# Group norm of the second recurrence by tile, in one phase with the output projection

**Trace summary.** The page is one execution under the profiler, slowest core; times in us unless marked ns, Lnnn a source line. Parts: engine busy times, 40 slices in busy tenths (PEclk is TensorE's granted clock), DMA queues, the critical chain, the costliest instruction groups (busy, mean ns, idle before and its releaser), DMA issues. The chain is left out here.

```text
span 3650.4 us, 46841 instructions
## 1 busy us (share of the span) xinstructions
PE 3290.5 (90%) x16986; PEld 2337.0 (64%) x16986; DVE 1665.0 (46%) x4166; ACT 708.0 (19%) x1578; POOL 601.1 (16%) x516
## 2 busy tenths in 40 slices
PE   8999769999989998998998988887899989888877
PEld 7887548888867887886787533343368874334433
DVE  2113442111136543111344877777614448777775
ACT  2100221101112111100141222222201322222222
POOL 0000000000000000000001444544300015444442
PEclk9999769999999998999999998999999999999999
DMA  4343003434422102444235999999943369999998
GB/s 180 147 153 130 1 1 136 154 136 152 151 102 94 47 4 104 149 172 153 104 139 214 421 422 422 422 422 421 385 164 116 127 262 420 421 422 422 422 421 338
DMA packets 113624, 827.95 MB, mean 227 GB/s; under 512 B 12528, under 2 KB 14064, under 8 KB 15120
## 3 DMA queue, kind: packets, MB, share of 16 engines
q0 software_dynamic: 73728, 536.90, 35.4%
q1 hardware_dynamic: 37184, 273.59, 20.0%
q10 hardware_dynamic: 2576, 15.59, 1.3%
HBM read 824.99 MB, written 1.05 MB: 226 GB/s over the span
## 5 line engine op out<-in xcount | busy, mean ns | idle before, releaser
L2638 PE MATMUL psum_all<-expert_rows,const_sb 128*128 128x512 f32 x2048 | 960.6, 626 | 187.6 <-ACT const_sb L2550 184.0
L2237 POOL DMA_INDIRECT expert_rows<-in_peer_uv_dram,head_experts x512 | 600.9, 1174 | 3004.8 <-issue 2089.1
L2638 PEld LDWEIGHTS psum_all<-expert_rows,const_sb 128*128 128x128 f32 x2048 | 400.4, 200 | 730.1 <-issue 468.6
L278 PE MATMUL psum_all<-xn,weight_ring 128*128 128x272 f32 (+1 forms) x3200 | 731.7, 392 | 9.4 <-DVEq L368 9.4
L2389 DVE CUSTOM_DVE_ANT_0 expert_rows<-expert_rows,xn 128x1024 f32<-128x1024 f32 x512 | 617.0, 1223 | 262.6 <-DMA expert_rows<-in_peer_uv_dram,head_experts 258.5
L278 PEld LDWEIGHTS psum_all<-xn,weight_ring 128*128 128x128 f32 x3200 | 612.4, 191 | 127.4 <-DMA weight_ring<-in_ffn_in_dram 9.3
L278 PE MATMUL psum_all<-hidden,weight_ring 128*128 128x272 f32 (+1 forms) x1408 | 318.6, 389 | 0.0
L278 PEld LDWEIGHTS psum_all<-hidden,weight_ring 128*128 128x128 f32 x1408 | 267.5, 190 | 50.5
L1893 PE MATMUL psum_all<-x,weight_ring 128*128 128x256 f32 x1024 | 228.6, 381 | 0.0
L2550 ACT ACTIVATE const_sb<-cst,head_weights 128x128 f32<-128x128 f32 x496 | 158.6, 390 | 324.8 <-DVE head_weights L2400 296.3
L1893 PEld LDWEIGHTS psum_all<-x,weight_ring 128*128 128x128 f32 x1024 | 191.7, 190 | 28.8 <-issue 3.5
(11 more groups left out here) (494 smaller groups left out, 3229.8 us busy)
## 6 DMA issues: line engine op xcount, KB each, us to landing
weight_ring<-in_ffn_in_dram SPq DMA_DIRECT2D x88, 1024.0 KB, 4.8
weight_ring<-in_w_in_dram SPq DMA_DIRECT2D x48, 1024.0 KB, 4.9
weight_ring<-in_ffn_out_dram SPq DMA_DIRECT2D x32, 1408.0 KB, 6.1
weight_ring<-in_hyb_in_dram SPq DMA_DIRECT2D x12, 1024.0 KB, 4.8
weight_ring<-in_peer_q_dram SPq DMA_DIRECT2D x12, 1024.0 KB
expert_rows<-in_w_v_dram ACTq DMA_DIRECT2D x8, 1024.0 KB
weight_ring<-in_br_attn_dram SPq DMA_DIRECT2D x8, 1024.0 KB, 6.9
weight_ring<-in_br_lru_dram SPq DMA_DIRECT2D x8, 1024.0 KB, 5.8
```

Of the source, the lines that this page charges most:

```text
L278: mm = pe.matmul(banks[s * halves + h], wt[:, h, k, :], rhs[:, k, :], start=(k == 0), stop=(k == ktiles - 1))
L2237: pool.indirect_dma_start(out=rows[:, j, :], out_offset=None, in_=a["peer_uv"], in_offset=bass.IndirectOffsetOnAxis(ap=idx[:, n, j:j + 1], ...
L2638: mm = pe.matmul(sums(n, half), diag[:, j, :], rows[:, j, D + half * 512:D + (half + 1) * 512], start=False, stop=last and j == TOPK - 1)
```

**Starting point.**

| what | value |
|---|---|
| median of 3 runs | 3652.09 us (3648.63 to 3654.5) |
| the profiled execution, its own time | 3652.24 us |
| span of its profile | 3650.4 us |
| granted TensorE clock, mean | 0.952 |
| TensorE (PE) busy | 3290.5 us, 90% |
| VectorE (DVE) busy | 1665.0 us, 46% |
| ScalarE (ACT) busy | 708.0 us, 19% |

**Reference program.**

```python
# y: (B, L, H, N); mean and variance over the 64 features of a head
y = (y - mean(y)) / sqrt(var(y) + 64e-5)
y = y.reshape(B, L, D) * ln_w + ln_b
bonus = sum(r_h * k_h * r_k, axis=-1) * v_h      # sum over the 64 features
h = h + ((y + bonus.reshape(B, L, D)) * g) @ w_o
```

**Patch.** The group norm and the output projection become one phase. Centring, squaring and the head sums go tile by tile. The product with `ln_w` is taken together with the gate, ahead of the scaling by the inverse root, and `(bonus + ln_b) * gate` is formed in the input stage, in `take_bonus`, so that behind the spreading each tile gets one product and one sum. The projection waits for each tile by `y_ready`. The row sums go to bank 0 in place of bank 7.

```diff
--- before.py
+++ after.py
@@ -1205,6 +1205,10 @@
 
                             dve.wait_ge(S.rk_sums, m + 1)
                             dve.tensor_tensor(bonus[:, m, :], side_bank(RK_SUM + m), v[:, m, 0:T], ALU.mult).then_inc(S.rk_read, 1)
+                            dve.wait_ge(S.side_read, GATE_OUT + m + 1)
+                            dve.wait_ge(S.rk_read, m + 1)
+                            step(dve.scalar_tensor_tensor(out=bonus[:, m, :], in0=bonus[:, m, :], scalar=vec(vcs, "ln_b", m, 1), in1=gate[:, m, :],
+                                                          op0=ALU.add, op1=ALU.mult))
 
                         norm_dve(dve, S, step, norm.rs[:, :])
                         gain = vec(vcs, "mix_norm", KD, KD)
@@ -1608,59 +1612,56 @@
                 tail_banks = [b[:, 0:T - META] for b in psum]
                 sq = sb("rw_sq", [P, KD, T - META], c3)
                 inverse = sb("rw_inverse", [RWKV_H, T - META], c3)[:, :]
-                with phase(nc, "sums", "centred", "y_squares", "variances", "y_root", "y_inverse", "y_spread") as (block, S):
+                with phase(nc, *NEXT_NORM, "sums", "centred", "y_squares", "variances", "y_root", "y_inverse", "y_spread", "y_ready", "tile_ready", "bank_free",
+                           shared=w.landed[(g + 3) % 2]) as (block, S):
+                    @block.sync
+                    def _(sp):
+                        load_rest(sp, g + 3, KD // 2, S.tile_ready, 2)
+
                     @block.tensor
                     def _(pe):
                         for m in range(KD):
                             pe.matmul(tail_banks[m], ones64, yt[:, m, tail], start=True, stop=True).then_inc(S.sums, 1)
-                        pe.wait_ge(S.y_squares, 1)
-                        head_sums(pe, cst, sq, KD, 2, tail_banks[7], S.variances)
+                        rows = 2 * KD
+                        for m in range(KD):
+                            pe.wait_ge(S.y_squares, m + 1)
+                            mm = pe.matmul(tail_banks[0][0:rows, :], const("pick_two", first=rows - 2 * (m + 1), n=rows), sq[:, m, :], start=(m == 0), stop=(m == KD - 1))
+                        mm.then_inc(S.variances, 1)
                         pe.wait_ge(S.y_inverse, 1)
                         for m in range(KD):
                             spread_head(pe, cst, inverse, m, 2, tail_banks[m]).then_inc(S.y_spread, 1)
+                        gemm_pe(pe, w, (g + 3) % 2, KD // 2, 2, yt[:, :, tail], tail_banks[0:4], S.tile_ready, S.bank_free, hidden=S.y_ready)
 
                     @block.scalar
                     def _(act):
-                        act.wait_ge(S.centred, 1)
-                        act.activation(sq[:, :, :], yt[:, :, tail], ACT.Square).then_inc(S.y_squares, 1)
+                        for m in range(KD):
+                            act.wait_ge(S.centred, m + 1)
+                            act.activation(sq[:, m, :], yt[:, m, tail], ACT.Square).then_inc(S.y_squares, 1)
                         act.wait_ge(S.variances, 1)
-                        act.activation(inverse, tail_banks[7][0:RWKV_H, :], ACT.Sqrt, bias=GN_EPS, scale=1.0 / RWKV_N).then_inc(S.y_root, 1)
+                        act.activation(inverse, tail_banks[0][0:RWKV_H, :], ACT.Sqrt, bias=GN_EPS, scale=1.0 / RWKV_N).then_inc(S.y_root, 1)
+                        squares_act(act, S, S.bank_free, 4, tail)
 
                     @block.vector
                     def _(dve):
                         step = Steps(dve, S.dve_step)
-                        dve.wait_ge(S.sums, KD)
+                        dve.sem_inc(S.bank_free, 4)
+                        dve.sem_inc(S.y_ready, 2)
                         for m in range(KD):
-                            last = dve.scalar_tensor_tensor(out=yt[:, m, tail], in0=tail_banks[m], scalar=-1.0 / RWKV_N, in1=yt[:, m, tail], op0=ALU.mult, op1=ALU.add)
-                        last.then_inc(S.centred, 1)
+                            dve.wait_ge(S.sums, m + 1)
+                            dve.scalar_tensor_tensor(out=yt[:, m, tail], in0=tail_banks[m], scalar=-1.0 / RWKV_N, in1=yt[:, m, tail],
+                                                     op0=ALU.mult, op1=ALU.add).then_inc(S.centred, 1)
+                        for m in range(KD):
+                            dve.wait_ge(S.y_squares, m + 1)
+                            dve.wait_ge(S.centred, m + 1)
+                            last = dve.scalar_tensor_tensor(out=yt[:, m, tail], in0=yt[:, m, tail], scalar=vec(vcs, "ln_w", m, 1), in1=gate[:, m, tail],
+                                                            op0=ALU.mult, op1=ALU.mult)
+                        step(last)
                         dve.wait_ge(S.y_root, 1)
                         dve.reciprocal(inverse, inverse).then_inc(S.y_inverse, 1)
                         for m in range(KD):
                             dve.wait_ge(S.y_spread, m + 1)
-                            last = dve.scalar_tensor_tensor(out=yt[:, m, tail], in0=yt[:, m, tail], scalar=vec(vcs, "ln_w", m, 1), in1=tail_banks[m],
-                                                            op0=ALU.mult, op1=ALU.mult)
-                        step(last)
-                        for m in range(KD):
-                            last = dve.scalar_tensor_tensor(out=yt[:, m, tail], in0=yt[:, m, tail], scalar=vec(vcs, "ln_b", m, 1), in1=bonus[:, m, tail],
-                                                            op0=ALU.add, op1=ALU.add)
-                        step(last)
-                        step(dve.tensor_tensor(yt[:, :, tail], yt[:, :, tail], gate[:, :, tail], ALU.mult))
-                with phase(nc, *NEXT_NORM, "tile_ready", "bank_free", shared=w.landed[(g + 3) % 2]) as (block, S):
-                    @block.sync
-                    def _(sp):
-                        load_rest(sp, g + 3, KD // 2, S.tile_ready, 2)
-
-                    @block.tensor
-                    def _(pe):
-                        gemm_pe(pe, w, (g + 3) % 2, KD // 2, 2, yt[:, :, tail], tail_banks[0:4], S.tile_ready, S.bank_free)
-
-                    @block.scalar
-                    def _(act):
-                        squares_act(act, S, S.bank_free, 4, tail)
-
-                    @block.vector
-                    def _(dve):
-                        dve.sem_inc(S.bank_free, 4)
+                            step(dve.tensor_tensor(yt[:, m, tail], yt[:, m, tail], tail_banks[m], ALU.mult))
+                            dve.tensor_tensor(yt[:, m, tail], yt[:, m, tail], bonus[:, m, tail], ALU.add).then_inc(S.y_ready, 1)
                         add_back(dve, S, 1.0, tail_banks[0:4], S.tile_ready, S.bank_free, tail, vec(vcs, "ffn_norm", 3 * KD, KD))
 
     ffn(0, 0, whole, vec(vcs, "mix_norm", 0, KD))
```

More of the change, by code:

```diff
@@ L1610, in rwkv @@
                 inverse = sb("rw_inverse", [RWKV_H, T - META], c3)[:, :]
-                with phase(nc, "sums", "centred", "y_squares", "variances", "y_root", "y_inverse", "y_spread") as (block, S):
-                    @block.tensor
-                    def _(pe):
-                        for m in range(KD):
-                            pe.matmul(tail_banks[m], ones64, yt[:, m, tail], start=True, stop=True).then_inc(S.sums, 1)
-                        pe.wait_ge(S.y_squares, 1)
-                        head_sums(pe, cst, sq, KD, 2, tail_banks[7], S.variances)
-                        pe.wait_ge(S.y_inverse, 1)
-                        for m in range(KD):
-                            spread_head(pe, cst, inverse, m, 2, tail_banks[m]).then_inc(S.y_spread, 1)
-                    @block.scalar
-                    def _(act):
-                        act.wait_ge(S.centred, 1)
-                        act.activation(sq[:, :, :], yt[:, :, tail], ACT.Square).then_inc(S.y_squares, 1)
-                        act.wait_ge(S.variances, 1)
-                        act.activation(inverse, tail_banks[7][0:RWKV_H, :], ACT.Sqrt, bias=GN_EPS, scale=1.0 / RWKV_N).then_inc(S.y_root, 1)
-                    @block.vector
-                    def _(dve):
-                        step = Steps(dve, S.dve_step)
-                        dve.wait_ge(S.sums, KD)
-                        for m in range(KD):
-                            last = dve.scalar_tensor_tensor(out=yt[:, m, tail], in0=tail_banks[m], scalar=-1.0 / RWKV_N, in1=yt[:, m, tail], op0=ALU.mult, op1=ALU.add)
-                        last.then_inc(S.centred, 1)
[L1636 to L1639, removed]
-                            last = dve.scalar_tensor_tensor(out=yt[:, m, tail], in0=yt[:, m, tail], scalar=vec(vcs, "ln_w", m, 1), in1=tail_banks[m],
-                                                            op0=ALU.mult, op1=ALU.mult)
-                        step(last)
-                        for m in range(KD):
-                            last = dve.scalar_tensor_tensor(out=yt[:, m, tail], in0=yt[:, m, tail], scalar=vec(vcs, "ln_b", m, 1), in1=bonus[:, m, tail],
-                                                            op0=ALU.add, op1=ALU.add)
```

(31 more changed lines are left out.)

**After the run.** About level: a run takes 0.45% less time than it did.

| | before | after |
|---|---|---|
| median of 6 runs each | 3650.47 us (3648.05 to 3654.94) | 3634.23 us (3629.41 to 3641.8) |
| ratio | | 0.9955, 95% interval 0.9941 to 0.9968 |
| span of the profile | 3650.4 us | 3629.1 us |
| mean granted clock | 0.952 | 0.957 |
| TensorE busy | 3290.5 us | 3278.9 us |

The kernel became faster by 16.2 us; 10.6 were forecast, with 5.1 to 16.1 as the range (3652.1, the median of the first three runs of the kernel before, less 3641.5, 3647 and 3636). The two spans differ by 21.3 us, of which 9.8 lie ahead of the group norm: its first matmul starts at 1344.03 in place of 1353.79, in code that the change all but leaves alone. So the stretch is compared by itself: from the first matmul of the head means to the last of the output projection.

The account below looks back on a forecast made before the run. Around the change TensorE has the work or waits for it. Gains of 4.5 + 6.5 - 1.0 = 10 us, plus 0.5 counted for the clock, gave 3641.5 us, range 3636 to 3647.

Parts of the forecast that it names:

- 4.5 us ahead of the head sums: TensorE's idle 4.8 us before the head sums shrink to about 0.3, as centring and squaring by tile run under the sums.
- 6.5 ahead of the projection: TensorE's idle 7.0 us before the output projection become about 0.5, as the projection takes its inputs tile by tile.
- 0.8 us of waits by tile: Idle time expected to remain in the stretch: about 0.3 us ahead of the head sums and about 0.5 ahead of the projection.
- the clock's term: Means, spreading and projection's start: with fewer gaps the granted clock may rise earlier, worth up to 3 us, counted as 0.5.
- The product moved under the head sums: Group norm: the new product with norm weight and gate, 8 x 0.48 us, runs under head sums of 6.0 us.
- the idle time at the reciprocal: Group norm, between head sums and spreading: TensorE's gap of 2.2 us stays.
- The input stage's price: Eight added operations of about 0.5 us; most find VectorE waiting, the last two delay the recurrence by 1.0 us.
- VectorE behind the spreading: Each tile costs VectorE a product and a sum, about 0.95 us with their semaphore, against 0.9 us of spreading.
- The forecast's way to a slower kernel: Half clock longer in the projection, VectorE behind the spreading, late input-stage operations over 1 us: 3655 us; slower given 0.02.
- a chain that starts earlier by as much: Everything behind the changed stretch, to the kernel's end, starts earlier by the whole gain.

**Why the prediction was wrong in size.**

The direction was right and the gain too small: 10.6 us forecast (3641.5 us), 16.2 measured (3634.23 us), just below the range, which ended at 3636. The stretch spoken of here runs from the first matmul of the head means (the sums of the group norm that give each head's mean) to the last matmul of the output projection. The front of the change is centring, squaring and head sums by tile; its back is the one phase with the projection, fed tile by tile, with bonus and gate prepared in the input stage.

- **Main cause of the measured gain: idle time of TensorE taken out of a chain.** In the stretch TensorE idled for 14.0 us before and for 2.2 after. That is 11.9 us, and the forecast had 4.5 us ahead of the head sums and 6.5 ahead of the projection, 11.0 in all: right mechanism, 0.9 too little, mostly since it left 0.8 us of waits by tile that did not appear (head sums and projection follow without a wait).
- **The step that failed: the clock's term, "worth up to 3 us; I count 0.5".** It was worth 4.8 us. The same matmuls of head means, head sums, spreading and projection took 49.2 us before and 44.4 after, the head sums alone 6.0 and 3.6, at granted clocks of 0.60 and 1.00 of full (0.50 of full is 1.2 GHz). With TensorE's gaps in the kernel before filled by matmuls whose results nobody reads, and the chain as long as before, the kernel took 3644.0 us (ratio 0.9981, 0.9971 to 0.9991) and these durations 43.1 us, 5.2 us of the fall behind the first filling. So the gaps cost more than their length: they also held the clock down in matmuls behind them. The Trainium skill, "TensorE: Matmul & The Clock Gate", section "What's actually happening", says that the throttled state is the default and activity releases it. The head sums agree, with 3.63 us in the filled kernel in place of 6.01; the spreading of the kernel before does not, as TensorE was busy for 7.17 of 7.17 us there and the granted clock stayed at 0.50.
- **Why it was undersized.** The forecast took the stages one by one at the durations of the old trace, though that trace gave the means, the head sums and the spreading at clocks of 0.5 to 0.6. The kernel after took 2.4 us off the head sums, 2.7 off the spreading and 0.9 off the means; the projection gave 1.2 back, since 5.2 us of its start now run at half clock and 2.9 did before.
- **How much of it is tied to the gaps.** The head sums took 3.63 us in all four profiles in which work filled the time ahead of them, and 5.7 to 6.0 in all four with the gap of 4.8 us: for these 2.4 us the tie is shown. For the spreading it is open. It took 7.19 us in three profiles of the kernel before, 5.79 with the gaps filled, and 4.23 with the back of the change alone, where TensorE's work and gaps ahead of it were those of the kernel before. For the means it is open too: they lie ahead of every gap that was closed, and took 6.7 us in the three profiles of the kernel before and 5.4 to 6.1 in the five of changed kernels.
- **Which part brings what.** The front alone: 3640.92 us, 10.2 us off the stretch (4.8 idle, 5.4 clock). The back alone: 3645.23 us, 9.5 us off the stretch (7.0 idle, 2.4 clock) less 1.0. The idle times of the parts add up to those of both together; the clock's parts don't: 5.4 and 2.4 us alone, 4.8 together.
- **The product moved under the head sums fits, but barely.** The forecast put the new product with norm weight and gate under head sums of 6.0 us. VectorE took 3.24 us for it, and the head sums now take 3.63; the idle time at the reciprocal stayed (2.24 us before, 2.31 after), as forecast.
- **The input stage's price was right at its end.** The forecast let the last two of eight added bonus operations delay the recurrence by 1.0 us. From the last product with r to the end of the stage's last bonus operation, 1.8 us became 2.8.
- **VectorE behind the spreading:** 0.95 us a tile forecast, 0.80 measured, and no wait of the projection. The forecast's way to a slower kernel named three things: VectorE falling behind the spreading did not happen, the input stage cost no more than 1 us, and the half clock in the projection did come (29.3 us became 30.5) but cost 1.2 us.
- **Larger than chance.** The stretch took 63.1 to 63.2 us in three profiles of the kernel before and 46.4 to 46.5 in two of the kernel after. Removed idle time less the input stage is 10.9 us, and the medians differ by 11.7 to 21.5. The front alone removed 4.8 us of idle time and gained 6.6 to 15.7; the filled kernel removed none from the chain and gained 3.3 to 10.6.
- **Still open:** what sets the moment at which the clock changes, and so what the spreading and the means would gain in other executions; and why the time behind the stretch was 2235.1 to 2238.6 us in the three profiles with one phase and 2230.1 to 2233.4 in the other five. The forecast took what follows as a chain that starts earlier by as much; the medians, 16.2 us apart for 15.7 by the sum, bear that out as a whole.

**What to carry to other kernels.**

Price a gap of TensorE by its length and by the clock of the matmuls behind it: where the old trace shows a granted clock under 1.0 next to gaps that the change closes, take the durations at full clock as the other bound of the sum, and don't count on all of it. A cheap test is to fill the gaps with matmuls that nobody reads, before the order of work is changed; here it gave 6.1 us on the stretch, 5.2 of them behind the first filling, without shortening the chain. And compare the stretch that was changed by itself, between two instructions that both kernels have, since the rest of a long kernel can move by more than the change is worth.

**What the hardware showed that was not expected.**

The time up to the change is not the same from one execution to the next, in code that is alike but for the 1.0 us of the input stage: the first matmul of the head means started between 1344.03 and 1356.54 us in the eight profiles, and the two profiles of the kernel after, the one at 1344.03 and the other at 1356.29, are 12.3 us apart. One place where that shows is the stretch from 250 to 275 us, where the granted clock was 0.86, 0.93 and 1.00 in the three profiles of the kernel before, and 1.00 and 0.86 in the two of the kernel after. The first profile of each:

```profile
250.00:275.00 25.00, 22.94 (x94) 18.69 (x93) 5.38 (x13) 3.65 (x7) 0.00 (x0) 0.86 0.39 142
```

```profile
250.00:275.00 25.00, 22.95 (x108) 18.90 (x107) 5.81 (x14) 3.53 (x7) 0.00 (x0) 1.00 0.40 144
```

TensorE was busy for as long in both, with 94 matmul records in the one and 108 in the other. The Trainium skill, "TensorE: Matmul & The Clock Gate", section "What's actually happening", says that the moment of the change varies from run to run of one kernel. These profiles agree, with clocks of 0.86 to 1.00 in that stretch of one and the same kernel. The 21 runs of the kernel before lie between 3640.02 and 3658.49 us; how much of that is the clock was not measured.

A busy TensorE was not always granted full clock: in the kernel before the spreading ran at 0.50 though TensorE was busy for 7.17 of 7.17 us, and in the filled kernel it ran at 0.63 while busy for 5.70 of 5.70 us.
